# Reordered expert loop, and row gathers that skip slots without a token, in a hybrid encoder block

**Profiler page.** The page is one execution under the profiler, slowest core; times in us unless marked ns, Lnnn a source line. Parts: engine busy times, 40 slices in busy tenths (PEclk is TensorE's granted clock), DMA queues, the critical chain, the costliest instruction groups (busy, mean ns, idle before and its releaser), DMA issues.

```text
span 939.7 us, 14622 instructions
## 1 busy us (share of the span) xinstructions
PE 839.6 (89%) x4259; PEld 697.9 (74%) x4260; DVE 467.2 (50%) x953; ACT 404.0 (43%) x664; POOL 198.9 (21%) x251
## 2 busy tenths in 40 slices
PE   6999998999999999999939999979888998998930
PEld 6899996777777777688838888767666876776720
DVE  6512214343343432455465667675577456557616
ACT  7311114665555553211134333335566456466514
POOL 0218602111111100000000000032344454353510
PEclk9999999999999999999979999979998999899975
DMA  8331111121121121744333323145899799889758
GB/s 304 49 82 45 45 45 60 53 90 67 67 89 67 67 90 45 298 161 162 120 127 143 113 91 113 68 158 165 288 303 342 230 261 262 273 264 337 185 119 321
DMA packets 40418, 144.88 MB, mean 154 GB/s; under 512 B 4720, under 2 KB 5104, under 8 KB 40384
## 3 DMA queue, kind: packets, MB, share of 16 engines
q1 hardware_dynamic: 28096, 100.53, 29.0%
q0 software_dynamic: 7808, 27.14, 12.8%
q10 hardware_dynamic: 4480, 16.78, 4.7%
HBM read 109.27 MB, written 35.16 MB: 154 GB/s over the span
## 4 chain that ended last, share of the span: by engine, by line
PE 74%; DVE 9%; DMA 5%; ACT 4%; issue 4%; DVEq 2%; ACTq 1%; SPq 0%; POOLq 0%; POOL 0%
PE bank L444 13%; PE bank L445 13%; PE bank L446 13%; PE bank L731 5%; PE bank L733 4%; PE bank L732 4%; PE bank L640 3%; PE bank L642 3%; PE bank L641 3%; PE bank L537 2%; DVEq L322 2%; DVE ew_lo L1386 2%; ACT ew_hi L980 2%; PE bank L658 1%; PE bank L725 1%
## 5 line engine op out<-in xcount | busy, mean ns | idle before, releaser
L444 PE MATMUL bank<-u_hi,w_hi 128*128 128x512 f32 (+2 forms) x496 | 181.4, 366 | 2.4 <-ACT sig L891 2.3
L445 PE MATMUL bank<-u_lo,w_hi 128*128 128x512 f32 (+2 forms) x496 | 178.5, 360 | 0.0
L446 PE MATMUL bank<-u_hi,w_lo 128*128 128x512 f32 (+2 forms) x496 | 177.4, 358 | 0.0
L1386 DVE TENSOR_TENSOR ew_lo<-ew_raw,ew_hi 128x1024 f32 (+1 forms) x96 | 112.1, 1221 | 37.9 <-ACT ew_hi L980 37.9
L1074 DVE TENSOR_TENSOR w_lo<-raw,w_hi 128x1024 fp32r<-128x1024 f32 x34 | 48.5, 1426 | 118.1 <-ACT w_hi L797 118.1
L444 PEld LDWEIGHTS bank<-u_hi,w_hi 128*128 128x128 f32 x496 | 93.2, 188 | 14.0 <-issue 3.3
L446 PEld LDWEIGHTS bank<-u_hi,w_lo 128*128 128x128 f32 x496 | 93.3, 188 | 11.1
L445 PEld LDWEIGHTS bank<-u_lo,w_hi 128*128 128x128 f32 x496 | 93.3, 188 | 9.9
L980 ACT ACTIVATE ew_hi<-ew_raw 128x1024 f32 (+1 forms) x96 | 94.3, 1053 | 12.6 <-issue 7.9
L731 PE MATMUL bank<-ew_hi,x_hi 128*128 x192 | 82.2, 428 | 14.2 <-DVE x_lo L1390 13.8
L1534 POOL COPY idx_s<-idx 128x1 int32 (+1 forms) x25 | 24.1, 966 | 303.9 <-DVE idx L1353 296.8
(11 more groups left out here) (242 smaller groups left out, 1608.5 us busy)
## 6 DMA issues: line engine op xcount, KB each, us to landing
ew_raw<-w_gu SPq DMA_DIRECT2D x64, 512.0 KB, 6.4
raw<-w_seq SPq DMA_DIRECT2D x34, 512.0 KB, 3.3
ew_raw<-w_d SPq DMA_DIRECT2D x32, 512.0 KB, 8.0
sig_scratch<-sig ACTq DMA_DIRECT2D x16, 512.0 KB, 2.6
sig<-sig_scratch ACTq DMA_DIRECT2D x8, 1024.0 KB, 5.0
acc_scratch<-h SPq DMA_DIRECT2D x9, 512.0 KB, 2.6
u_scratch<-u SPq DMA_DIRECT2D x9, 512.0 KB, 2.9
x_in<-x SPq DMA_DIRECT2D x8, 512.0 KB, 7.1
```

The lines of the kernel that those rows point to most:

```text
L444: mm(dst, wh, hi[:, cols], start=first, stop=False)
L445: mm(dst, wh, lo[:, cols], start=False, stop=False)
L446: return mm(dst, wl, hi[:, cols], start=False, stop=last_)
L1386: v.tensor_tensor(w[1], ew_raw[:, c, :], w[0].bitcast(F32), ALU.subtract).then_inc(ew_lo_ready, 1)
```

**Old kernel.**

| what | before |
|---|---|
| median of 3 runs | 942.45 us |
| profiled execution, its own time | 941.51 us |
| span of the profile | 939.7 us |
| TensorE matmul busy | 839.6 us (89%) |
| VectorE busy | 467.2 us (50%) |
| ScalarE busy | 404.0 us (43%) |
| GpSimd busy | 198.9 us (21%) |
| mean granted TensorE clock | 0.954 |
| DMA traffic | 144.88 MB, 154 GB/s mean |

**Task.**

```python
mixed = g[:, :, 0] * ya + g[:, :, 1] * yp
h = h + mixed @ w_o
h = h + _hier_moe(_rms_norm(h, ffn_norm_g), w_rg, b_rg, w_re, b_re, w_gate, w_up, w_down)
y = _rms_norm(h, final_norm_g)

def _hier_moe(u, ...):
    g_prob = softmax(t @ w_rg + b_rg)
    g_top, g_idx = lax.top_k(g_prob, 1)
    e_top, e_idx = lax.top_k(e_sel, TOP_K_INNER)          # 2 of the group's 4
    e_w = softmax(e_top) * g_top
    hg = jnp.einsum('nd,edf->nef', t, w_gate)
    hu = jnp.einsum('nd,edf->nef', t, w_up)
    h = silu(hg) * hu * gates[:, :, None]
    return jnp.einsum('nef,efd->nd', h, w_down)
```

**Change tried.** In the expert loop TensorE turns the tokens of tile j + 2 instead of j + 1, and does so behind the down product of tile j - 1 instead of ahead of it; the first tiles are written out by hand, and the last pair turns nothing. ScalarE and VectorE follow that order: the second half of a new expert's weights comes right after the sigmoid and the hidden product, then the tokens of tile j + 2, then the hidden rows, and on ScalarE the copy of the result last. GpSimd issues gathers two tiles further ahead of the scatters, and leaves out the gather of a tile that does not exist. Gathers get a bounds check that skips indices of slots without a token; GpSimd fills the two token buffers with zeros once before. Outside the loop TensorE waits for the scaled router weights at the first router product instead of ahead of the output projection, does the second last sorting product ahead of the wait for the last tile of h, and makes 10 warm-up transposes instead of 40 before the loop.

```diff
--- before.py
+++ after.py
@@ -283,7 +283,7 @@
             sem("any_ready"), sem("ranked"), sem("keys_ready"), sem("gate_keys"), sem("sorted"))
         idx_ready, cols_ready, rows_ready, plan_ready = (
             sem("idx_ready"), sem("cols_ready"), sem("rows_ready"), sem("plan_ready"))
-        idx_copied = sem("idx_copied")
+        idx_copied, xg_zeroed = sem("idx_copied"), sem("xg_zeroed")
         xg_in = [sem(f"xg_in{i}") for i in range(2)]
         ew_in = [sem(f"ew_in{i}") for i in range(NEC)]
         ew_hi_ready, ew_lo_ready = sem("ew_hi_ready"), sem("ew_lo_ready")
@@ -622,8 +622,6 @@
             pairs(pe, KT, branch)
 
 
-            pe.wait_ge(wr_ready, 1)
-
             def out_part(i, steps):
                 tok = slice(i * P, (i + 1) * P)
                 for k in steps:
@@ -654,6 +652,7 @@
             def route(i):
                 pe.wait_ge(ht0_ready, i + 1)
                 pe.wait_ge(ht1_ready, i + 1)
+                pe.wait_ge(wr_ready, 1)
                 for k in range(KT):
                     last = mm(bk(6)[:, i * NR:(i + 1) * NR], h_t[:, i % 2, k, :], w_r[:, k, :], start=k == 0, stop=k == KT - 1)
                 last.then_inc(routed, 1)
@@ -694,9 +693,9 @@
                 out_part(i, (6, 7))
 
 
+            sort_slots(TT - 2)
             pe.wait_ge(h_ready, TT)
             turn_h(TT - 1)
-            sort_slots(TT - 2)
             route(TT - 1)
             keep_warm(WARM // 2)
             rank(TT - 1)
@@ -711,7 +710,7 @@
                 last = mm(bk(1)[0:1, n * NJ:(n + 1) * NJ], cols3[:, n:n + 1], cst[:, C_ID:C_ID + NJ], start=True, stop=True)
             last.then_inc(rows_ready, 1)
             sort_last(1)
-            keep_warm(WARM)
+            keep_warm(WARM // 4)
 
 
             pe.wait_ge(plan_ready, 1)
@@ -766,22 +765,28 @@
                                      (GUC + k, slice(c * HALF, (c + 1) * HALF)), k == 0, k == 1)
                 last.then_inc(down_done, 1)
 
-            def expert_pair(r):
+            def expert_pair(r, last=False):
 
                 for s in range(2):
                     j = r * 2 + s
-                    first = isinstance(r, int) and j == 0
                     gate_up(j, s)
-                    turn_x(j + 1, 1 - s, r + s)
-                    if not first:
-                        down(j - 1, 1 - s)
+                    down(j - 1, 1 - s)
+                    if not last:
+                        turn_x(j + 2, s, r + 1)
                     turn_h(j, s)
 
             turn_x(0, 0, 0)
-            expert_pair(0)
-            expert_pair(1)
-            with pe.Fori(2, more + 1) as r:
+            gate_up(0, 0)
+            turn_x(1, 1, 0)
+            turn_h(0, 0)
+            gate_up(1, 1)
+            turn_x(2, 0, 1)
+            down(0, 0)
+            turn_x(3, 1, 1)
+            turn_h(1, 1)
+            with pe.Fori(1, more) as r:
                 expert_pair(r)
+            expert_pair(more, last=True)
             down(more * 2 + 1, 1)
 
 
@@ -999,23 +1004,24 @@
                 after(act, y_stored[s], r * 16)
                 fn(y_sb[:, s, :].rearrange("p (c n) -> p c n", c=2), bank[3][:, :, :], ACT.Copy).then_inc(y_copied, 1)
 
+            def split_next(j, part):
+                before = table(act, T_EXP, j, NE - 1)
+                new = table(act, T_NEW, j + 1, 1)
+                with act.If(new == 1):
+                    keep_ew_hi(before, j, part)
+
             def expert_pair(r, last=False):
                 for s in range(2):
                     j = r * 2 + s
-                    first = isinstance(r, int) and j == 0
                     if not (last and s == 1):
-                        before = table(act, T_EXP, j, NE - 1)
-                        new = table(act, T_NEW, j + 1, 1)
-                        with act.If(new == 1):
-                            keep_ew_hi(before, j, FIRST_BLOCKS)
+                        split_next(j, FIRST_BLOCKS)
                     gate_sig(j, s)
-                    keep_xt_hi(j + 1, 1 - s)
-                    if not first:
-                        keep_y(j - 1, 1 - s, r - 1 + s)
+                    if not (last and s == 1):
+                        split_next(j, SECOND_BLOCKS)
+                    if not last:
+                        keep_xt_hi(j + 2, s)
                     keep_ht_hi(j, s)
-                    if not (last and s == 1):
-                        with act.If(new == 1):
-                            keep_ew_hi(before, j, SECOND_BLOCKS)
+                    keep_y(j - 1, 1 - s, r - 1 + s)
 
             act.wait_ge(wo_done, TT)
             keep_ew_hi(-1, 0, (0, 4))
@@ -1025,9 +1031,19 @@
             keep_xt_hi(0, 0)
             act.wait_ge(plan_ready, 1)
             more = act.value_load(texp_i[0:1, T_PAIRS:T_PAIRS + 1], min_val=5, max_val=13) + 2
-            expert_pair(0)
-            expert_pair(1)
-            with act.Fori(2, more) as r:
+            split_next(0, FIRST_BLOCKS)
+            gate_sig(0, 0)
+            keep_xt_hi(1, 1)
+            keep_ht_hi(0, 0)
+            split_next(0, SECOND_BLOCKS)
+            split_next(1, FIRST_BLOCKS)
+            gate_sig(1, 1)
+            keep_xt_hi(2, 0)
+            split_next(1, SECOND_BLOCKS)
+            keep_xt_hi(3, 1)
+            keep_ht_hi(1, 1)
+            keep_y(0, 0, 0)
+            with act.Fori(1, more) as r:
                 expert_pair(r)
             expert_pair(more, last=True)
             keep_y(more * 2 + 1, 1, more)
@@ -1406,21 +1422,23 @@
                 after(dve, he_turned, j - 1)
                 v.tensor_tensor(he[:, s, :], ha[:, s, :], bk(2 + s)[:, DE:2 * DE], ALU.mult).then_inc(he_ready, 1)
 
+            def split_next(j, part):
+                before = table(dve, T_EXP, j, NE - 1)
+                new = table(dve, T_NEW, j + 1, 1)
+                with dve.If(new == 1):
+                    keep_ew_lo(before, part)
+
             def expert_pair(r, last=False):
                 for s in range(2):
                     j = r * 2 + s
-                    first = isinstance(r, int) and j == 0
                     if not (last and s == 1):
-                        before = table(dve, T_EXP, j, NE - 1)
-                        new = table(dve, T_NEW, j + 1, 1)
-                        with dve.If(new == 1):
-                            keep_ew_lo(before, FIRST_BLOCKS)
+                        split_next(j, FIRST_BLOCKS)
                     hidden(j, s)
-                    keep_xt_lo(j + 1, 1 - s)
+                    if not (last and s == 1):
+                        split_next(j, SECOND_BLOCKS)
+                    if not last:
+                        keep_xt_lo(j + 2, s)
                     keep_ht_lo(j, s)
-                    if not (last and s == 1):
-                        with dve.If(new == 1):
-                            keep_ew_lo(before, SECOND_BLOCKS)
 
             keep_ew_lo(-1, (0, 3))
             dve.wait_ge(sorted_, TT + 1)
@@ -1429,9 +1447,18 @@
             keep_ew_lo(-1, (3, NEC))
             dve.wait_ge(plan_ready, 1)
             more = dve.value_load(texp_i[0:1, T_PAIRS:T_PAIRS + 1], min_val=5, max_val=13) + 2
-            expert_pair(0)
-            expert_pair(1)
-            with dve.Fori(2, more) as r:
+            split_next(0, FIRST_BLOCKS)
+            hidden(0, 0)
+            keep_xt_lo(1, 1)
+            keep_ht_lo(0, 0)
+            split_next(0, SECOND_BLOCKS)
+            split_next(1, FIRST_BLOCKS)
+            hidden(1, 1)
+            keep_xt_lo(2, 0)
+            split_next(1, SECOND_BLOCKS)
+            keep_xt_lo(3, 1)
+            keep_ht_lo(1, 1)
+            with dve.Fori(1, more) as r:
                 expert_pair(r)
             expert_pair(more, last=True)
 
@@ -1519,6 +1546,9 @@
             pairs(pool, NCH, stage)
 
 
+            pool.wait_ge(wo_done, TT)
+            g.memset(xg[:], 0.0).then_inc(xg_zeroed, 1)
+            pool.wait_ge(xg_zeroed, 1)
             pool.wait_ge(idx_ready, 1)
             for s in range(2):
                 pool.wait_ge(u2_stored[s], 16 * (TT // 2 + 1 - s))
@@ -1536,7 +1566,8 @@
                 after(pool, x_turned, j - 1)
                 carry_waits()
                 g.indirect_dma_start(xg[:, s, :], None, u2_d.ap(),
-                                     bass.IndirectOffsetOnAxis(ap=idx_s[:, s:s + 1], axis=0)).then_inc(xg_in[s], 16)
+                                     bass.IndirectOffsetOnAxis(ap=idx_s[:, s:s + 1], axis=0),
+                                     bounds_check=SEQ - 1, oob_is_err=False).then_inc(xg_in[s], 16)
 
             def scatter(j, s, r, carried):
                 after(pool, y_stored[s], r * 16)
@@ -1555,15 +1586,18 @@
             gather(1, 1, 0, 1)
             gather(2, 0, 1, 2)
             gather(3, 1, 1, 3)
-            scatter(0, 0, 0, 4)
-            with pool.Fori(1, more) as r:
+            gather(4, 0, 2, 4)
+            gather(5, 1, 2, 5)
+            scatter(0, 0, 0, 6)
+            with pool.Fori(1, more - 1) as r:
                 for s in range(2):
```

(13 more changed lines are left out.)

**Effect.** Change in run time: -3.3%.

The changed kernel takes 911.53 us (median of 4 runs, 909.41 to 913.41) against 942.74 us before (941.26 to 944.29, runs beside it): a ratio of 0.9668, 95% interval 0.964 to 0.9696, or 31 us less. The profiled execution has a span of 910.7 us, against 939.7.

What follows compares the result with a forecast made beforehand. The prediction took TensorE's stream to bound this part of the program. It summed 10.5 (router-weight wait) + 3 (warm-up) + 1 (sorting product) + 13 (loop) = 27.5 us saved, so 915 us, range 904 to 928.

Steps and rivals of the forecast that it cites:

- The wait ahead of the output projection: Output projection: waiting for router weights only at the first routing product lets TensorE follow the split block by block; 10.5 us.
- one of eight steps: Output projection: the last split block is ready near 483.9, leaving 1.6 us and the first tile at 486 or 487.
- The start of the loop: Before the expert loop: 3 us from ten instead of forty warm-up transposes, another 1 us from the sorting product.
- 30 warm-up transposes less: Before the expert loop: forty take 4.53 us, ten would take 1.1; counted 3 us, as gather and token split may lag.
- the moved sorting product: Before the expert loop: a sorting product moved into a wait gives 1 us.
- The skipped gathers: Expert loop: fewer gathered rows only relieve the DMA engines; no gain of their own was counted.
- The loop: Expert loop: tokens turned two tiles ahead and the down product before the hidden rows' turn shorten TensorE's waits; 13 us.
- half of the 25 us of waits for x_lo and he: Expert loop: of TensorE's 14.2 us before first products and 11.0 before turning hidden rows, about half saved: 13 us.
- The way to be slower: Expert loop: ScalarE holds back each of 15 expert changes by some 3 us, 45 lost, 973 us; slower had chance 0.04.

**Why the prediction was right in size and only half right about what frees the loop.**

The forecast was 915 us, in a range of 904 to 928; the kernel took 911.53. The main cause of the 31 us is the order of the expert loop, 18 us: with only that order put into the kernel before, it went from 941.65 to 923.88 us. Next comes the wait for the router weights, which alone gave 9.4 us (941.65 to 932.21). The 4 us that are left go to the start of the loop, by difference and by the traces; that part was not run alone. Point by point:

**The wait ahead of the output projection: forecast 10.5 us, measured 9.4 alone, and 9.5 at the first tile of h in the trace.** TensorE had sat until 484.2 us for router weights that it needs only in the first router product. With the wait moved it starts at 475.2, behind the first of eight split blocks. The sum let the splits set the pace, with one of eight steps (1.6 us) left behind the last of them. In the trace TensorE never waits for a split again: it works without a gap from 475.2 until the tile is added at 487.75, 3.7 us behind the last split. The missing microsecond is clock: its first seven matmuls come about 0.43 us apart (clock 0.50, the lower level of 1.2 GHz) and later ones 0.23 (2.4 GHz), which is about 1.4 us.

**The start of the loop: forecast 3 us for 30 warm-up transposes less and 1 us for the moved sorting product.** Between the last tile of h and the first turn of tokens the traces show 25.9 us before, 23.5 after, and 21.7 in the changed kernel without the skipping of slots and its zero fill: 4.2 us won in that last one, the size forecast, and 2.4 in the kernel as changed. The sum of 4 was right there because two misses cancel: up to the transposes 2.0 us were won and not 1, and the ten that are left take 2.3 us at half clock and not 1.1, so that their part is 2.2 us and not 3. What the kernel as changed lost again is the next point.

**The zero fill: not in the sum.** GpSimd fills the token buffers at 592.25 us for 1.8 us, while VectorE works on the last keys of a tile. One of those instructions took 1835 ns in place of 346, and from the first to the last tile of h it is 106.4 us with the fill and 105.1 without, 1.3 more. The timeline shows it, first after, then after without fill and skipping (a trace that runs 1.2 us later from the first tile of h on, so the last rows of the two must not be compared as they stand):

```profile
592.25 1.80 POOL L1550 MEMSET xg<- 128x2048 f32 x1 [270.89 <-PE bank L640]
592.30 1.90 DVE L1331 TENSOR_SCALAR slot_oh<-cst,rs 128x128 f32<-128x128 f32 x2
594.12 1.20 DVE L1340 TENSOR_TENSOR h<-bank,raw 128x1024 f32<-128x1024 f32 x1
```

```profile
593.54 0.60 DVE L1331 TENSOR_SCALAR slot_oh<-cst,rs 128x128 f32<-128x128 f32 x2
594.06 1.22 DVE L1340 TENSOR_TENSOR h<-bank,raw 128x1024 f32<-128x1024 f32 x1
```

The Trainium skill, page "SBUF — State Buffer", section "Who interferes with whom", says that a GpSimd instruction holds the port pair that it shares with VectorE to its end, and that a tensor_scalar in a two-port mode is blocked fully meanwhile. By that rule, VectorE stands until the fill ends; the trace agrees: the blocked pair ends 0.15 us after the fill does (594.20 against 594.05), in all three kernels with the fill it took 1.90 us and in the others 0.60.

The delay also hit TensorE, which now does a sorting product ahead of the last tile of h: it waited 2.2 us for the held keys, and its clock fell to the lower level for that product and the next transposes. Windows over these, with the fill and without (the granted clock is third from the end):

```profile
594.30:596.30 2.00, 1.95 (x5) 1.52 (x6) 1.02 (x1) 0.94 (x1) 0.00 (x0) 0.50 0.08 31
```

```profile
594.20:595.40 1.20, 1.11 (x5) 0.73 (x5) 1.07 (x1) 0.09 (x1) 0.00 (x0) 1.00 0.02 7
```

That is the 1.8 us between 23.5 and 21.7; a second kernel with both the fill and the moved product shows 23.4. In the traces the fill so costs 3.1 us ahead of the loop. The medians of the two kernels (911.53 with it and 911.66 without) do not show these 3 us, and why is open.

**The skipped gathers: forecast nothing, measured nothing.** Alone they made the kernel 2.6 us slower by the medians (944.27 against 941.65, ratio 1.0024, 1.0001 to 1.0047), of which the fill explains 1.3 in the trace; taken out of the changed kernel they left it where it was (911.66 against 911.53). 4.2 of the 4.7 MB saved are 1024 rows of 4 KB, but the packets hardly fell: those under 512 bytes rose from 4720 to 5729. No product had waited for a gather in the loop before.

**The loop: forecast 13 us, measured 17 us in the trace from the first to the last sigmoid. The size was nearly right and the reason only half.** With the order alone the kernel won 18 us by its median; in its trace 14.2 of them lie between these sigmoids and 2.9 behind the last. The forecast gave the gain to the tokens that are turned two tiles ahead, which takes their split out of the way of the first products, and took the early second half of a new expert's weights for the danger in the change. The runs show that the early half is no danger but the part that the rest depends on. With the second half put back to the end of the tile, tokens still two ahead, the kernel took 935.3 us, 24 more: the whole gain of the loop and some of the rest, and TensorE waited 11.2 us for he (the gated hidden product) and 9.7 for x_lo (the low part of the tokens). With the early half alone, tokens one ahead, it gained 8 us (940.63 to 932.55). Both together give 18, so by the medians the turn two tiles ahead is worth about 10 us once the half is early, and costs about 8 (253.9 to 261.7 us between the sigmoids) where it is late. The reason is in the timeline of two new experts in a row. Before, ScalarE began the second half 4.9 us behind the sigmoid and ran straight into the next first half; VectorE then had that in front of the gated product, which came 4.1 us behind its sigmoid, and TensorE waited for he, and behind it for x_lo. In the kernel after the second half begins 3.0 us behind the sigmoid and the product comes after 1.7 us. In the tiles looked at, the start of the second half behind the sigmoid is 3.0 us after, 3.9 with the early half alone, 4.9 before and 5.65 with the late half and the new turn; the way from the first to the last sigmoid is 237.0, 244.2, 253.9 and 261.7 us in that order. The early half needs the turn two ahead to pay in full: with the turn one ahead TensorE still waited 10.9 us for x_lo and 6.4 us for gathers.

**How the gain is made up: here luck helped.** The forecast counted half of the 25 us of waits for x_lo and he. These waits nearly went: x_lo, he and h_lo (the low part of the hidden rows) together took 27.0 us before and 5.9 after. But idle time that the profile calls "issue" rose from 1.6 to 11.4 us in front of the same products, in 15 places, and a wait of 1.8 us for the copy of a result is new. Ahead of each gate and up product stand a register load from the tile table and its waits; that this load is what shows there was not tried. From the first product to the last sigmoid TensorE's idle time fell by 8.6 us only, less than the 13 of the sum.

The other 8.0 us of the 16.6 are less busy time for the same matmuls, and the sum had no term for that: TensorE's granted clock, 0.95 before and 0.99 after in the loop. In each of the five slow tiles before, TensorE had waited 1.9 to 2.3 us for he and then 0.8 to 1.4 us for x_lo, and over the 4 to 5 us behind these waits its clock was 0.50 to 0.61. After, the clock fell once behind the loop's start, near 829 us, behind idle times of 0.4 and 1.6 us. So the loop's 13 us came out near the measured 17 because the clock gave back what the waits fell short of. "TensorE: Matmul & The Clock Gate" in the Trainium skill, section "What's actually happening", has a clock with two levels that activity raises; the trace agrees with two distances, 0.43 and 0.23 us.

**The way to be slower: forecast a chance of 0.04, with 973 us.** It needed ScalarE, which takes the second half of the weights ahead of the hidden rows and waits for the down product first, to hold back each of 15 expert changes by 3 us. In the kernel after ScalarE does wait so, 34.1 us in 15 waits, but it had that time: it is 60% busy in the loop, and the hidden rows it delays are due only after the next gate and up product. TensorE has no wait for hidden rows left there.

**What to carry to other kernels.**

When an engine splits or loads in blocks for the step after next, ask which block stands in front of the short operation that the bottleneck engine waits for, and give the long blocks the place right behind it; here a late place cost 24 us and undid a deeper lookahead, which paid about 10 us only with the early one. Waits that are removed can also give back clock, so count both. Put a wait at its first use, not ahead of the loop that contains the use: 9.4 us for one moved line. Bytes saved on a transfer that nobody waits for were worth nothing here, and the fill that the saving needed set VectorE back by 1.3 us.

**What the runs showed of the hardware.**

- A 1.80 us fill by GpSimd held a VectorE tensor_scalar of 128x128 for 1835 ns in place of 346: the instruction stood until the fill had ended.
- A gather with a bounds check made no fewer packets. With it and without it in the new order the queue of the gathers and scatters had 7664 packets, and those under 512 bytes rose from 4704 to 5729 for 1024 rows skipped, a third of them, with 4.2 MB less. The median landing time fell from 9.3 to 8.4 us in the old order and from 6.1 to 5.4 us in the new one.
- Fewer waits on TensorE paid nearly twice: 8.6 us of idle time less in the loop, and 8.0 us less busy time at a mean granted clock of 0.99 instead of 0.95. In the slow tiles before, the clock fell though no single wait was longer than 2.3 us: behind a wait of 2.03 us and, two matmuls later, one of 1.27 us it stood at 0.50 for 4.6 us. The other way, ten warm-up transposes took 2.34 us at the lower level, where ten of the forty before took 1.1 us.
